# A one-core decoder step: the state-space stage rebuilt around a second copy of its input

## The edit

The stage receives two more inputs, made on the host by reordering alone: `xu`, the input x in block layout, which a DMA puts straight into `U`, and `gu`, the gain in the same layout. With them the selection products go, both those for the input and those for the output.

- The norm is also taken in block layout: squares of `U` on ACT, eight products with `same` on PE, one reduction on DVE. ACT multiplies `U` by the gain, 64 operations of 40 elements (`gains`); DVE multiplies it by the reciprocal root (`scale_u`). The norm in the old layout goes to the end of the stage (it serves the skip term only).
- Range reduction is two operations instead of five. The coefficients and the powers that build `AM` lie in PSUM (`COEF`, `AR`, `AI`), and for the first half so does the partial product `PT`.
- `AM`, `TM` and `CM` exist for both halves. The second half's `AM` is built by DVE between the first half's turn-backs. The first half's masks go to ACT (8 operations of 128 elements for each 8 groups).
- The projection and its swap share two PSUM banks, with one `VB` instead of two.
- Outputs have the data stationary (`U`, `HM`: 40 columns) and the matrices moving (128 columns), in 16 units of four groups. ACT copies each to `YT`, and 64 transposes of 40x128 move them back.
- SP loads the first six weight tiles when the second half's states are done, and stores the states after that.

```diff
+            sp.wait_ge(sem("swapped"), 6)
             sp.wait_ge(sem("states_done"), 2)
+            for n in range(RING):
+                sp.dma_start(raw[n][:, :], wd[n]).then_inc(loaded[n], 16)
             sp.dma_start(hp_out, HP[:, :]).then_inc(sem("stored"), 16)
...
-            sp.wait_ge(sem("y_mixed"), 8)
-            for n in range(RING):
-                sp.dma_start(raw[n][:, :], wd[n]).then_inc(loaded[n], 16)
...
+            def gains(hf):
+                for g_ in range(hf * GH, hf * GH + GH):
+                    ins = a.activation(U[:, g_, :], U[:, g_, :], ACT.Copy, scale=GU[:, g_:g_ + 1])
+                ins.then_inc(sem("u_gained"), 1)
...
+            def masks(j):
+                act.wait_ge(sem("toep_made"), 2 * j + 2)
...
+                for s in range(L):
+                    cols = slice(s * H, (s + 1) * H)
+                    ins = a.activation(TM[0][:, 8 * j:8 * j + 8, cols], src[:, :, cols], ACT.Copy,
+                                       scale=tmask[:, s * H:s * H + 1])
+                ins.then_inc(sem("toep_ready"), 2)
+
+            gains(0)
+            act.wait_ge(sem("decay8_ready"), 1)
+            decays(0)
+            turns(0)
+            gains(1)
+            for b in range(8):
+                a_turned(b)
+                if b % 2:
+                    masks(b // 2)
+                    v_out(0, b // 2)
...
+            def part_of_turn(x, t, last):
+
+                link(v.tensor_scalar(t, x, MAGIC, None, ALU.add))
+                v.scalar_tensor_tensor(out=x, in0=t, scalar=MAGIC, in1=x, op0=ALU.subtract, op1=ALU.subtract)\
+                    .then_inc(last, 1)
...
+            phases(0)
+            dve.wait_ge(sem("b_loaded"), 32)
+            for s in range(L):
+                input_side(0, s)
+                if s == 3:
+                    dve.wait_ge(sem("squ_summed"), 8)
+                    v.tensor_reduce(ssq[:, :], ps[:, 7, 0:8 * UC].rearrange("p (g n) -> p n g", g=8), AX_X, ALU.add)\
+                        .then_inc(sem("ssq_ready"), 1)
...
+            scale_u(1)
...
+            chain(0)
+            dve.wait_ge(sem("a_built"), 2)
+            phases(1)
...
+            chain(1)
+
+            dve.wait_ge(sem("vec_loaded"), 16)
+            norm(0, G_MIX0, sem("xn_ready"))
...
+            for c in range(4):
+                mixed(c)
+            lo(dense(0))
+            lo(dense(1))
+            for k in range(2):
+                xn_lo(k + 1, k, XNL, XN, XNH)
+            for c in range(4, 8):
+                mixed(c)
...
+            def outputs(u):
...
+                for g in range(4):
+                    out = ps[0:UC, Y_BANK[u % 4], g * P:(g + 1) * P]
+                    k = 4 * (u % 8) + g
+                    t_.matmul(out, U[:, 4 * u + g, :], TM[hf][:, k, :], start=True, stop=False)
+                    mm = t_.matmul(out, HM[:, k, :], CM[hf][:, k, :], start=False, stop=True)
+                mm.then_inc(sem("y_made"), 1)
...
+            blocks(0)
+            swap_states(0)
+            blocks(1)
+            for u in range(4):
+                outputs(u)
+            swap_states(1)
+            for u in range(4, 8):
+                outputs(u)
+            for c in range(4):
+                move(c)
+            for u in range(8, 16):
+                outputs(u)
+            for c in range(4, 8):
+                move(c)
```

More of the change, by code:

```diff
@@ L469, in _ @@
             act.wait_ge(sem("sin9_ready"), 3)
-            a.activation(ER[:, :, :], ER[:, :, :], ACT.Sin, scale=-1.0, bias=halfpi[:, :])\
+            a.activation(ER[:, :, :], ER[:, :, :], ACT.Sin, scale=-TWO_PI, bias=halfpi[:, :])\
                 .then_inc(sem("sin9_ready"), 1)
[L473 to L476, removed]
@@ new lines, in v_out @@
+            def v_out(hf, j):
+                act.wait_ge(sem("v_made"), 4 * hf + j + 1)
+                if hf and j == 0:
+                    act.wait_ge(sem("states_done"), 1)
+                v4 = ps[:, 6:8, 0:4 * UC]
+                for i in range(2):
+                    a.copy(VS[:, 8 * j + 4 * i:8 * j + 4 * i + 4, :],
+                           ps[:, 6 + i, 0:4 * UC].rearrange("p (g n) -> p g n", g=4)[:, :, NB:UC]).then_inc(sem("vs_ready"), 1)
+                a.copy(VB[:, :].rearrange("p (b n) -> p b n", b=2), v4).then_inc(sem("v_in_sbuf"), 1)
@@ new lines, in _ @@
+            gains(0)
[8 more added lines that the diff above has]
+                    v_out(0, b // 2)
+            act.wait_ge(sem("states_done"), 1)
+            decays(1)
+            turns(1)
+            for b in range(8):
+                a_turned(8 + b)
+                if b % 2:
+                    v_out(1, b // 2)
@@ new lines, in _, with project @@
+            norm(0)
+            def project(hf, b):
+                if b == 0:
+                    pe.wait_ge(sem("u_ready"), hf + 1)
+                    pe.wait_ge(sem("root_ready"), 1)
+                    if hf:
+                        pe.wait_ge(sem("states_done"), 1)
+                else:
+                    pe.wait_ge(sem("v_turned"), 4 * hf + b)
+                pe.wait_ge(sem("at_ready"), 8 * hf + 2 * b + 2)
+                for g in range(8):
+                    mm = t_.matmul(ps[:, 6 + g // 4, (g % 4) * UC:(g % 4 + 1) * UC], AT[:, g, :],
+                                   U[:, hf * GH + 8 * b + g, :], start=True, stop=True)
+                mm.then_inc(sem("v_made"), 1)
@@ L1336, in _, with swap, blocks @@
+            def swap(hf, b):
+                pe.wait_ge(sem("v_in_sbuf"), 4 * hf + b + 1)
+                for i in range(2):
+                    mm = t_.matmul(ps[:, 6 + i, 4 * UC:8 * UC], swp[:, :], VB[:, i * 4 * UC:(i + 1) * 4 * UC],
+                                   start=True, stop=True)
+                mm.then_inc(sem("v_swapped"), 1)
+            def blocks(hf):
+                pe.wait_ge(sem("a_built"), hf + 1)
                 for b in range(8):
-                    if b >= 2:
+                    if b >= 2 or hf:
@@ new lines, in move @@
+            def move(c):
+                pe.wait_ge(sem("y_in_sbuf"), 2 * c + 2)
+                if c == 0:
+                    pe.wait_ge(sem("v_turned"), 8)
+                elif c == 1:
+                    pe.wait_ge(sem("states_done"), 2)
+                else:
+                    pe.wait_ge(sem("y_mixed"), c - 1)
+                for s in range(L):
+                    mm = t_.transpose(ps[:, 6 + c % 2, s * UC:(s + 1) * UC], YT[0:UC, c, s, :, :].rearrange("p g h -> p (g h)"),
+                                      ident[0:UC, 0:UC])
+                mm.then_inc(sem("y_moved"), 1)
@@ L1709 @@
     xT = x.T.reshape(KC, P, NT).transpose(1, 0, 2)
+    xs = np.zeros((L, H, G, UC), x.dtype)
+    xs[:, :, :, :NB] = x[:TP].reshape(NB, L, G, H).transpose(1, 3, 2, 0)
+    xs[SMID, :, :, NB:] = x[TP:].reshape(TS, G, H).transpose(2, 1, 0)
+    gain = np.tile(a["g_mix"][0].reshape(G, H).T, (L, 1))
     vecs = np.stack([c8(v) for v in (a["g_mix"][0], a["g_mix"][1], a["g_ffn"][0], a["g_ffn"][1],
```

484 lines of the change are left out of this document (236 added, 248 removed).

## What the kernel has to compute

```python
h   = rmsnorm(x, g_mix[0])                  # stage changed here: the S5 mixer
bu  = B_bar @ h_group                       # 64 groups of 16 channels, 64 complex states each
s_t = lam_bar * s_{t-1} + bu_t              # scan over 256 tokens (one step for each decoded token)
y   = Re(C s) + d_skip * h
z   = gelu(y); gl = z @ w_glu               # GLU, 8 weight tiles
x   = x + gl[:, :D] * sigmoid(gl[:, D:])
x   = x + swiglu(rmsnorm(x))                # dense, 2816 wide
k, v = rmsnorm(x) @ w_kv                    # K/V, then windowed attention with sinks
x   = x + attention(...) @ w_o
x   = x + top2_of_8_experts(rmsnorm(x))     # 8 experts, 3584 wide
y   = rmsnorm(x)
```

## Where the time went without the edit

| | |
|---|---|
| median of three runs | 1753.37 us |
| profiled execution, device time | 1749.23 us |
| its span, first to last instruction | 1747.5 us |
| mean granted TensorE clock | 0.926 |
| PE, DVE, ACT, POOL busy | 93%, 73%, 54%, 6% |
| DMA, mean over the span | 242 GB/s |

### Its profile

One profiled execution on the slowest core, in us unless ns is written; L12 is line 12 of the kernel. 1 busy time (PEld: TensorE's weight loads), 2 busy tenths in 40 slices (PEclk: granted clock), 3 DMA queues, 4 the chain that ended last, 5 costly groups with the idle time before them and its releaser, 6 DMA issues.

```text
span 1747.5 us, 22663 instructions
## 1 busy us (share of the span) xinstructions
PE 1631.0 (93%) x8522; PEld 1374.0 (79%) x8523; DVE 1278.8 (73%) x1211; ACT 943.1 (54%) x839; POOL 98.6 (6%) x121
## 2 busy tenths in 40 slices
PE   5979878999988987999999999999999999999996
PEld 2469778999978776888888788888788888888884
DVE  7966345566354435688898788888888988898884
ACT  2022034443344423677676677676676776776772
POOL 2660010200010000000000000000000000000000
PEclk8986589999998557999999999999999999999997
DMA  1000065955455002599898799998899998899990
GB/s 64 23 2 1 7 233 169 251 203 183 169 169 199 1 1 97 220 365 371 339 365 317 299 363 369 336 362 318 325 358 361 349 358 324 327 374 353 361 351 27
DMA packets 61648, 422.25 MB, mean 242 GB/s; under 512 B 8142, under 2 KB 8294, under 8 KB 11505
## 3 DMA queue, kind: packets, MB, share of 16 engines
q1 hardware_dynamic: 58496, 411.03, 62.8%
q0 software_dynamic: 3056, 9.85, 2.9%
HBM read 413.97 MB, written 6.88 MB: 241 GB/s over the span
## 4 chain that ended last, share of the span: by engine, by line
PE 90%; DVE 5%; ACT 2%; issue 2%; DMA 0%; SPq 0%; DVEq 0%; ACTq 0%
PE ps L1398 24%; PE ps L1399 24%; PE ps L1400 23%; PE ps L1305 3%; PE ps L1593 1%; PE ps L1606 1%; PE ps L1287 1%; PE ps L1376 1%; PE ps L1377 1%; PE ps L1390 1%; PE ps L1326 1%; PE ps L1351 1%; PE ps L1486 1%; ACT WH L516 1%; PE ps L1513 1%
## 5 line engine op out<-in xcount | busy, mean ns | idle before, releaser
L980 DVE TENSOR_TENSOR WL<-raw,WH 128x2048 fp32r<-128x2048 f32 x387 | 886.1, 2292 | 221.2 <-ACT WH L516 217.9
L516 ACT CAST WH<-raw 128x2048 fp32r<-128x2048 f32 x387 | 739.5, 1912 | 209.3 <-PE ps L1400 205.2
L1398 PE MATMUL ps<-WH,XEH 128*128 128x512 f32 x896 | 361.5, 403 | 8.2 <-DVE WL L980 3.7
L1399 PE MATMUL ps<-WL,XEH 128*128 128x512 f32 x896 | 353.7, 395 | 0.0
L1400 PE MATMUL ps<-WH,XEL 128*128 128x512 f32 x896 | 348.9, 389 | 0.0
L1398 PEld LDWEIGHTS ps<-WH,XEH 128*128 128x128 f32 x896 | 168.7, 188 | 46.1 <-DVE WL L980 3.9
L1400 PEld LDWEIGHTS ps<-WH,XEL 128*128 128x128 f32 x896 | 168.8, 188 | 42.9
L1399 PEld LDWEIGHTS ps<-WL,XEH 128*128 128x128 f32 x896 | 169.1, 189 | 31.9
L1398 PE MATMUL ps<-WH,AFH 128*128 128x512 f32 x448 | 178.9, 399 | 0.0
L1400 PE MATMUL ps<-WH,AFL 128*128 128x512 f32 x448 | 177.6, 397 | 0.0
L1399 PE MATMUL ps<-WL,AFH 128*128 128x512 f32 x448 | 177.5, 396 | 0.0
(11 more groups left out here) (356 smaller groups left out, 2019.2 us busy)
## 6 DMA issues: line engine op xcount, KB each, us to landing
raw<-in_we SPq DMA_DIRECT2D x336, 1024.0 KB, 5.8
raw<-in_wd SPq DMA_DIRECT2D x51, 1024.0 KB, 5.1
bias_rows<-SC POOLq DMA_DIRECT2D x1, 3072.0 KB, 36.1
BIAS<-bias_rows POOLq DMA_DIRECT2D x16, 128.0 KB, 9.6
X<-in_xT SPq DMA_DIRECT2D x1, 1056.0 KB, 5.4
out_yT<-XN SPq DMA_DIRECT2D x2, 528.0 KB, 2.7
out_ks<-KCT POOLq DMA_DIRECT2D x1, 1024.0 KB, 5.0
out_vs<-VC POOLq DMA_DIRECT2D x1, 1024.0 KB, 9.7
```

What stands on the lines that cost most here:

```text
L516: a.copy(WH[tile[2] % SPLIT][:, :], raw[slot_][:, :]).then_inc(sem("hi_made"), 1)
L980: v.tensor_tensor(WL[tile[2] % SPLIT][:, :], raw[tile[2] % RING][:, :], hi_, ALU.subtract)\
L1398: t_.matmul(out, sh, mh, start=first, stop=False)
L1399: t_.matmul(out, sh, ml, start=False, stop=False)
```

## On the chip

The kernel now needs 2.7% less time.

The changed kernel takes **1706.69 us**, the median of four runs (1701.64 to 1711.81), against 1755.03 (1750.53 to 1756.71): a ratio of 0.9731, 95% interval 0.9703 to 0.976. The forecast was 1704, with a range of its own of 1690 to 1722. The profiled execution took 1701.64, with a span of 1699.9; it is the fastest of the four.

The account below looks back on a forecast made before the run. No engine binds throughout before the first GLU gate; chains of waits decide. Five stretches sum to 202.5 us against 251.75, 49 less: 1749.23 gives 1700, plus 4.1 for the median makes 1704 us, own range 1690 to 1722.

Parts of the forecast that it names:

- D: Last state to second half's scan: 34 us, from 28 to 38; the measured 27.8 counts only from that half's first projection.
- E: Second half's scan to first GLU gate: 63 us, from 56 to 80, including 4 for PE's clock coming back.
- the sum: Five stretches from start to first GLU gate, 66 + 28 + 11.5 + 34 + 63 = 202.5 us, against 251.75 before.
- the part behind the gate: From the first GLU gate to the end: nothing changes, 1495.7 us.
- A: Start to first projection: 66 us, from 62 to 73, with ACT's queue as the chain after DVE's 45.7.
- PSUM operands: DVE's 512-wide operations with an operand in PSUM take about 0.7 us even beside a busy POOL.
- The rival: POOL slows DVE in spite of PSUM operands, 18 operations in each of two stretches: 27 us more, 1731; chance 0.10.
- B: First projection to the first half's scan: 28 us, from 24 to 33, with DVE's 24 plus POOL's price.
- C: First half's scan to its last state: 11.5 us, as before.
- The fourth rival: PE never leaves 1.2 GHz from first projection to last move, decided in second half's rounds: 65 us more, 1769; chance 0.05.
- Weights: End of the stage: SP loads weights 30 us before they are wanted, so the old 17.2 us is gone.
- the third rival: Transposes alone let the clock fall: 6 us for 64 moves, 3 for first GLU products, 1713; chance 0.07.

Follow-up runs that it names:

- E1: Changed kernel, but ACT makes the first 32 gains while it waits for the norm's sum; 1704.21 us, single execution.
- E2: Changed kernel, but coefficients, powers and the first half's partial product lie in SBUF instead of PSUM; 1729.99 us, single execution.
- E4: Changed kernel, but the swap of the second half's states stands behind two units of outputs instead of four; 1713.46 us, single execution.
- E7: Changed kernel, but the fifth move's eight 40-column transposes are issued 32 times over; 1736.21 us, single execution.
- E3: Changed kernel, but the skip term's norm is taken where DVE waits for the second half's gains, one operation a chunk; 1699.82 us, single execution.
- E6: Changed kernel, but the outputs' operands are exchanged: matrices stationary, 40 data columns moving instead of 128; 1727.03 us, single execution.
- E5: Changed kernel, but the first six weight tiles load only when all moves are mixed, with roundings and rests after; 1718.90 us, single execution.
- E9: Changed kernel, but the four 128-column transposes of the second half's second block are issued 64 times over; 1719.24 us, single execution.
- E8: Changed kernel with several edits joined: gains early or on POOL, norm moved, second HM placed apart, AT copies early, moves between outputs; 1687.23 us.

## Review

### Why the prediction was right, and where it was not

- **The agreement is in part luck.** The profiled execution is the fastest of four, and its D (27.8) and E (59.0) are at the low end of what the same code took elsewhere (27.8 to 36.1, 58.9 to 62.9). Its front was 1.9 us shorter than the sum; the part behind the gate, forecast as unchanged, took 3.6 more than before, and the median lies 5.05 above the profiled execution, not 4.1.
- **A** came out to the microsecond for the reason given: ACT's queue (E1). DVE's part ended 1.0 early (roots at 44.71 for 45.7; the phases took 4.4 for 5), 64 gains took 1.2 more (0.22 for 0.20); these cancel.
- **PSUM operands**: right, and large (E2). The rival had the price right too: 27 forecast, 24 measured in A and B, though as 16.3 and 8.0 and not in equal parts.
- **B**: DVE binds it, with POOL's price on six of the eight SBUF additions (1.13 to 1.49; the last two, behind POOL's end, 0.69) and two of the four turn-backs, as in the term (28.8).
- **C**: 11.4.
- **D**: right in this execution, but its bounds were not. I gave 28 to 38 from the states on; in the changed kernel it was 35.4, in E4 and E7 some 43.6 (106.2 to 149.8 in E4). The fourth rival asked whether PE leaves 1.2 GHz in these rounds and took it as all or nothing. What happens is in between: in some executions the clock rises and falls within the rounds, which costs up to 8 us, far from the 65 of that rival.
- **E**: 59.0 against 63, with one wrong step. "These wait until scan + 5.6 and end at + 7.7" is true of the swaps, but not a step of the chain: `HM` waits for the last of eight units of outputs (E4). The last state was done 19.5 after the scan's start, where I had 19, and that is luck: the steps I named between the swaps and the last state reach only about + 13 (an estimate: in the first half 5.2 us lie between them, 101.0 to 106.2), and the wait that I left out made up the rest. Further on the last addition came at + 51, where the sum had + 48 and 4 set aside for the clock, and from there the gate took 8.0 instead of 11: the first passes began at 191.9, beside the third rest (192.8), which the sum had ahead of them. The norm on the path (E3) and the outputs at full clock (E6) held.
- **Weights**: I let the 17.2 us of the old end go at a stroke. Only 8 to 9 of it was the wait for the transfer (E5); the rest was passes and rests, which the sum had counted again under E.
- **Transposes**: the moves at 161.3 and 169.3 (24 of the 64) ran at 0.50, straight out of PE's idle time, so they don't tell. The other 40 found the clock at 1.00 that the outputs had left and took some 0.08 each (16 in 1.20 us at 186.93). E7 shows that a long row of such moves lets the clock fall, as the third rival had it; E9 shows that it isn't because they are transposes. In the kernel as it is the 24 cost about 1 us more than at full clock, where the rival had 6.

### What to carry to other kernels

Cut the program at the milestones of its chain and add up by stretch: five terms, each from rows, gave 202.5 us where 200.6 were measured (in the fastest of four executions), while the shares of busy time would have named PE. Where POOL slowed DVE in SBUF, moving one operand to PSUM was worth more than any single reordering tried here (24 us against 7 for E1 and E3 and 8 to 9 for E5), and a piece of work moved into a gap must be priced for the company that it gets there (E3). In a stage of small dependent steps a single run's time says little when the clock can fall: compare the stretch that was edited.

### What the runs showed of the hardware

- With the operands of the outputs exchanged, the same products were granted 0.50 to 0.58 with 40 columns moving (E6) and 0.89 to 1.00 with 128.
- 256 transposes of 128 columns held 1.00 for 27.9 us (E9); in a row of 280 transposes of 40 columns the clock fell from 1.00 to 0.50 with PE busy throughout (E7).
- The same round took 6.65 or 9.93 us by the clock it was granted, and which it got differed between executions (changed kernel, E4).
- One 264-column DVE operation on SBUF took 1.18 us beside POOL (9.46 over 8) and 0.42 alone (3.32 over 8, E8).
